# Pairs of gathered rows dealt apart over the turns of a PEER layer, with another order in the first and the last turn

### What is the reference?

```python
def peer_ffn(h, lp):
    q = (h @ lp['peer_wq']).reshape(b, t, PEER_HEADS, PEER_DQ)
    s1 = jnp.einsum('bthd,hkd->bthk', q[..., :half], keys[0]).astype(jnp.float32)
    s2 = jnp.einsum('bthd,hkd->bthk', q[..., half:], keys[1]).astype(jnp.float32)
    v1, i1 = lax.top_k(s1, PEER_TOPK)
    v2, i2 = lax.top_k(s2, PEER_TOPK)
    ...
    gates = jax.nn.softmax(top_s, axis=-1)
    ...
    def one_block(args):
        xb, eb, gb = args
        act = jnp.einsum('td,ted->te', xb, u_tab[eb]).astype(jnp.float32)
        act = jax.nn.gelu(act, approximate=False) * gb
        return jnp.einsum('te,ted->td', act.astype(xb.dtype), v_tab[eb])
```

### Which lines change?

- Which pairs a turn does now stands in two lists, one for dots (`DEALT`) and one for row sums (`SUMMED`): four in turn 0, five in turn 30, one in the last, and six in the others. One more dot in turns 3, 6, ..., 24, and one more sum in the turn after each of those.
- GpSimd gathers U rows one pair ahead of V rows.
- The loops over turns on ScalarE and VectorE are written out.
- Turn 0 has another order: the first dot before the first addition, the second addition before the second low part of V, the second dot and the second sum.
- The last turn: its second and third low parts of V are made in the turn before; the load of the gate row and of the last tile's residual is issued at its start; the multiplication with the gate row (`last_tile_gated`) stands before the low parts of units 4 and 5.
- End of choosing: key scores go in after 2 of a query's 16 matmuls, not after 8; two low parts of the first turn's U move from GpSimd to VectorE; the places of the gathered rows are worked out after the third round of marks.

```diff
 ROWS = SUPER + XROWS
-SEVEN = (18, 21, 24, 27)
-LAST = {}
-for _s in range(min(SEVEN), NS):
-    _p = _s * ROWS + sum(_s > v for v in SEVEN) - (_s == NS - 1)
-    LAST[_s] = range(_p, min(_p + ROWS + (_s in SEVEN) - (_s == NS - 2), NS * ROWS))
-assert LAST[NS - 1][0] % ROWS == SUPER - 1 and LAST[NS - 1][-1] == NS * ROWS - 1
+EXTRA = range(3, 25, 3)
+DEALT, SUMMED = [], []
+for _s in range(NS):
+    for _rows, _more in ((DEALT, _s in EXTRA), (SUMMED, _s - 1 in EXTRA)):
+        _p = _rows[-1].stop if _rows else 0
+        _rows.append(range(_p, min(_p + ROWS + _more - 2 * (_s == 0) - (_s == NS - 2), NS * ROWS)))
+assert DEALT[NS - 1] == SUMMED[NS - 1] == range(NS * ROWS - 1, NS * ROWS)
 GT = 32
...
                         for k in range(KT):
-                            if k == KT // 2:
+                            if k == 2:
                                 key_scores(*scores)
...
                     pool.tensor_tensor(xl[:], h2T[:, :, 0:DTOK], xh[:].bitcast(f32), ALU.subtract).then_inc(s_xl, 1)
-                    for j in range(SUPER):
+                    for j in range(GROUP):
                         u_low(pool, 0, j)
...
                             top16([(sc[:, t, j, :], s2[:, t, j, :], vv[:, j, t, :], ii[:, j, t, :]) for t in range(LT)])
+                        if isinstance(m, int) and m == PH - 1:
+                            dve.wait_ge(s_ul, GROUP)
+                            u_low(dve, 0, GROUP)
                         for at0, r0, r1, width in ((0, 0, CROWS, TOPK), (CROWS * TOPK, CROWS, TOPK, CTAIL)):
...
                     rows_of_input()
-                    with dve.Fori(1, PH) as m:
+                    with dve.Fori(1, PH - 1) as m:
                         choose(m)
+                    choose(PH - 1)
                     dve.drain().then_inc(s_pairs, 1)
-                    dve.scalar_tensor_tensor(ef, pairs[:, DT - 1, 0, :], float(NKEYS), pairs[:, DT - 1, 1, :], ALU.mult, ALU.add)
-                    dve.drain()
-                    dve.tensor_scalar(eu, ef, KSCALE, None, ALU.mult)
-                    dve.drain().then_inc(s_ef, 1)
-                    dve.scalar_tensor_tensor(ef, pairs[:, DT, 0, :], float(NKEYS), pairs[:, DT, 1, :], ALU.mult, ALU.add)
-                    dve.tensor_copy(gate[:, :, 0:SUPER], pairs[:, DT, 2, :].rearrange("p (n e) -> p n e", e=SUPER))
-                    dve.drain()
-                    dve.tensor_scalar(eidx[:, :, 0:SUPER], ef.rearrange("p (n e) -> p n e", e=SUPER), KSCALE, None, ALU.mult)
+                    u_low(dve, 0, GROUP + 1)
+                    def places():
+                        dve.scalar_tensor_tensor(ef, pairs[:, DT - 1, 0, :], float(NKEYS), pairs[:, DT - 1, 1, :], ALU.mult, ALU.add)
+                        dve.drain()
+                        dve.tensor_scalar(eu, ef, KSCALE, None, ALU.mult)
+                        dve.drain().then_inc(s_ef, 1)
+                        dve.scalar_tensor_tensor(ef, pairs[:, DT, 0, :], float(NKEYS), pairs[:, DT, 1, :], ALU.mult, ALU.add)
+                        dve.tensor_copy(gate[:, :, 0:SUPER], pairs[:, DT, 2, :].rearrange("p (n e) -> p n e", e=SUPER))
+                        dve.drain()
+                        dve.tensor_scalar(eidx[:, :, 0:SUPER], ef.rearrange("p (n e) -> p n e", e=SUPER), KSCALE, None, ALU.mult)
                     dve.wait_ge(s_prev, 1)
...
                         marks(n)
+                        if n == 2:
+                            places()
                         if n in (11, 26):
...
             assert xl_at + 2 * ROW + 8 * P + 108 * LT <= 4 * ROW
-            ending = lambda s: isinstance(s, int) and s in LAST
             HALVES = [slice(0, D // 2), slice(D // 2, D)]
...
-                    def turn(s, more, more2, extra=lambda i: None):
+                    def turn(s, more, more2, extra=lambda: None):
...
                         sp.wait_ge(s_po, KT * s + 4); v_unit(sp, s, 5)
-                        extra(0)
                         if more:
...
                         sp.wait_ge(s_po, KT * s + 8); v_unit(sp, s, 7)
-                        extra(1)
+                        extra()
                         if more:
...
-                    def end_loads(i):
-                        if i == 0:
-                            sp.dma_start(g2row[:], vec_dram[3:4, :].partition_broadcast(P)).then_inc(s_back[0], 16)
-                            residual(LT - 1)
-                        else:
-                            residual(0)
-                            for j in range(2):
-                                sp.dma_start(ln2[:, j, :], lnv[2 + j:3 + j, :].partition_broadcast(P)).then_inc(s_back[1], 16)
-                            for t in range(1, LT - 1):
-                                residual(t)
+                    def end_loads():
+                        residual(0)
+                        for j in range(2):
+                            sp.dma_start(ln2[:, j, :], lnv[2 + j:3 + j, :].partition_broadcast(P)).then_inc(s_back[1], 16)
+                        for t in range(1, LT - 1):
+                            residual(t)
                     sp.wait_ge(s_pa, SUPER * NS)
+                    sp.dma_start(g2row[:], vec_dram[3:4, :].partition_broadcast(P)).then_inc(s_back[0], 16)
+                    residual(LT - 1)
                     turn(NS - 1, False, False, end_loads)
...
+                    def u_rows(s, par, i):
+                        pool.wait_ge(s_udone, ROWS * s + i + 1)
+                        pool.sem_inc(s_passed)
+                        rows(peer_u, Ub, (ROWS * par + i) % 2, s_u, par, i)
+                    def v_rows(s, par, i):
+                        pool.wait_ge(s_vdone, ROWS * s + i + 1)
+                        pool.sem_inc(s_passed)
+                        rows(peer_v, Vb, (ROWS * par + i) % 2, s_v, par, i)
                     def turn(s, par, more):
-                        for i in range(ROWS):
-                            slot = (ROWS * par + i) % 2
-                            pool.wait_ge(s_udone, ROWS * s + i + 1)
-                            pool.sem_inc(s_passed)
-                            rows(peer_u, Ub, slot, s_u, par, i)
-                            pool.wait_ge(s_vdone, ROWS * s + i + 1)
-                            pool.sem_inc(s_passed)
-                            rows(peer_v, Vb, slot, s_v, par, i)
+                        for i in range(ROWS - 1):
+                            u_rows(s, par, i + 1)
+                            v_rows(s, par, i)
                         if more:
                             stage_in(s + 1, 1 - par)
+                            u_rows(s + 1, 1 - par, 0)
+                        v_rows(s, par, ROWS - 1)
                     stage_in(0, 0)
+                    u_rows(0, 0, 0)
                     with pool.Fori(0, NS // 2 - 1) as r:
...
                         def weigh(i):
-                            if not ending(s):
-                                weigh_dot(s, i)
-                            elif i < len(LAST[s]):
-                                weigh_dot(LAST[s][i] // ROWS, LAST[s][i] % ROWS)
+                            if i < len(DEALT[s]):
+                                weigh_dot(DEALT[s][i] // ROWS, DEALT[s][i] % ROWS)
                         if not more:
-                            v_high(act, s, 2); v_high(act, s, 3)
+                            weigh(0)
                             act.wait_ge(s_pa, SUPER * NS)
                             act.activation(eyeA[:], ident, ACT.Copy, scale=ALPHA).then_inc(s_diag, 1)
-                            weigh(0)
-                            v_high(act, s, 4); v_high(act, s, 5)
-                            weigh(1)
-                            v_high(act, s, 6); v_high(act, s, 7)
-                            weigh(2)
+                            for u in range(4, 8):
+                                v_high(act, s, u)
                             for k in range(KT):
...
                         v_high(act, s, 2); v_high(act, s, 3)
-                        if not (isinstance(s, int) and s == 0):
+                        if s:
                             u_high(act, s + 1, 1)
...
                         dense_gelu(act, s + 1, 2); keep_high(s + 1, 0); keep_high(s + 1, 1)
-                        if more2: u_high(act, s + 2, 0)
+                        if more2:
+                            u_high(act, s + 2, 0)
+                        else:
+                            v_high(act, s + 1, 2); v_high(act, s + 1, 3)
                         dense_gelu(act, s + 1, 3)
-                        weigh(5)
-                        if ending(s):
-                            weigh(6)
+                        weigh(5); weigh(6)
                     keep_high(0, 0); keep_high(0, 1)
-                    turn(0, True, True)
-                    with act.Fori(1, min(LAST)) as s:
-                        turn(s, True, True)
-                    for s in LAST:
+                    for s in range(NS):
```

(67 more changed lines are left out.)

### What did one profiled run look like?

How to read it: one execution, slowest core, us unless ns; L and a number is a source line. 1 busy time by engine, 2 the same in 40 slices (tenths; PEclk the granted TensorE clock), 3 DMA queues, 4 the chain that set the end, 5 groups by cost and what they waited for, 6 DMA issues and landing times.

```text
span 3572.5 us, 57702 instructions
## 1 busy us (share of the span) xinstructions
PE 3464.5 (97%) x20856; PEld 3077.8 (86%) x20856; DVE 2845.7 (80%) x3758; ACT 1189.6 (33%) x1911; POOL 1143.6 (32%) x988
## 2 busy tenths in 40 slices
PE   7999999999998999998899999999999999999997
PEld 3688888888886786457799999999999999999996
DVE  2556665665666425989899999999999999999998
ACT  1223323322323212117633333333333333333332
POOL 1344444444442444111222222222222323233220
PEclk9999999999999998999999999999999999999999
DMA  9443344344334532314899999999999999999996
GB/s 384 175 142 130 124 140 138 124 137 138 129 123 154 210 131 106 106 71 153 284 391 392 376 396 378 386 388 377 398 377 391 390 381 402 384 403 383 395 392 244
DMA packets 233677, 958.05 MB, mean 268 GB/s; under 512 B 23050, under 2 KB 64618, under 8 KB 158210
## 3 DMA queue, kind: packets, MB, share of 16 engines
q1 hardware_dynamic: 171730, 541.78, 41.2%
q0 software_dynamic: 55296, 402.68, 27.5%
q10 hardware_dynamic: 6576, 12.65, 1.1%
HBM read 918.06 MB, written 33.65 MB: 266 GB/s over the span
## 4 chain that ended last, share of the span: by engine, by line
PE 46%; DVE 4%; DMA 1%; issue 0%; DVEq 0%; ACT 0%; SPq 0%; ACTq 0%
PE PS L2095 8%; PE PS L2094 8%; PE PS L2096 8%; PE PS L1370 7%; PE PS L1369 7%; PE PS L1368 7%; DVE Ub L2273 1%; DVE acc_r L2283 1%; DVE VL L1360 1%; DMA xb<-x_dram 0%; DVE acc_x L2283 0%; DVE acc_d L2268 0%; DVE UL L1340 0%; DMA VR<-peer_vt 0%; DVE yst L2298 0%
## 5 line engine op out<-in xcount | busy, mean ns | idle before, releaser
L2095 PE MATMUL PS<-AL,VH 128*128 128x320 f32 x2048 | 636.9, 311 | 0.0
L1368 PE MATMUL PS<-xh,UH 128*128 128x320 f32 x2016 | 625.9, 310 | 0.0
L1369 PE MATMUL PS<-xl,UH 128*128 128x320 f32 x2016 | 623.0, 309 | 0.0
L1370 PE MATMUL PS<-xh,UL 128*128 128x320 f32 x2016 | 622.9, 309 | 0.0
L437 PE MATMUL PS<-hH,WH 128*128 128x512 f32 (+1 forms) x1312 | 479.0, 365 | 2.4 <-POOL WL L900 1.3
L438 PE MATMUL PS<-hL,WH 128*128 128x512 f32 (+1 forms) x1312 | 461.1, 351 | 0.0
L439 PE MATMUL PS<-hH,WL 128*128 128x512 f32 (+1 forms) x1312 | 460.8, 351 | 0.0
L2047 POOL DMA_INDIRECT Ub<-peer_u,stage x192 | 246.5, 1284 | 589.8 <-DVE Ub L2273 559.3
L2047 POOL DMA_INDIRECT Vb<-peer_v,stage x192 | 215.4, 1122 | 669.9 <-DVE acc_r L2283 403.4
L2095 PEld LDWEIGHTS PS<-AL,VH 128*128 128x128 f32 x2048 | 386.3, 189 | 0.2 <-issue 0.2
L1368 PEld LDWEIGHTS PS<-xh,UH 128*128 128x128 f32 x2016 | 378.7, 188 | 0.0
(11 more groups left out here) (348 smaller groups left out, 6982.9 us busy)
## 6 DMA issues: line engine op xcount, KB each, us to landing
VR<-peer_vt SPq DMA_DIRECT2D x256, 512.0 KB
UR<-peer_ut SPq DMA_DIRECT2D x126, 1024.0 KB
AW<-wada SPq DMA_DIRECT2D x128, 512.0 KB, 3.6
WR<-wseq SPq DMA_DIRECT2D x224, 256.0 KB, 2.6
wr<-wmod SPq DMA_DIRECT2D x32, 1024.0 KB, 10.1
gates_dram<-GS SPq DMA_DIRECT2D x10, 2048.0 KB, 9.0
GB<-gates_dram SPq DMA_DIRECT2D x31, 640.0 KB
oR<-wout SPq DMA_DIRECT2D x32, 512.0 KB, 3.7
```

The lines of the kernel that those rows point to most:

```text
L1368: pe.matmul(dst, high[:, j % 2, k, :], xh[:, k, :], start=(k == 0), stop=False)
L1369: pe.matmul(dst, high[:, j % 2, k, :], xl[:, k, :], start=False, stop=False)
L1370: last = pe.matmul(dst, low[:, j % 2, k, :], xh[:, k, :], start=False, stop=(k == KT - 1))
L2095: pe.matmul(low, VH[:, slot, j, cols], AL[:, :, b, :], start=False, stop=False)
```

### How fast was the old version?

| | before |
|---|---|
| median of 3 runs | 3573.08 us (3572.38 to 3575.06) |
| the profiled execution | 3574.26 us, span 3572.5 us |
| TensorE (PE) busy | 3464.5 us, 97% of the span |
| VectorE (DVE) busy | 2845.7 us, 80% |
| ScalarE (ACT) busy | 1189.6 us, 33% |
| GpSimd (POOL) busy | 1143.6 us, 32% |
| DMA | 958.05 MB, mean 268 GB/s |
| chain that ended last, by engine | PE 46%, DVE 4%, DMA 1% |

### What was predicted before the run?

From 1750 us on TensorE was taken as the limit, with VectorE under 2 us to spare in a plain turn. Gains of 5 + 4 + 6 + 3 = 18 us took 3573 to 3555 us, range 3544 to 3567.

### What happened to the run time?

The kernel now needs 3.8% more time.

The kernel after took 3707.92 us (median of 4 runs, 3704.61 to 3708.95), and the kernel before 3572.94 us in the same comparison: 135 us slower, ratio 1.0381 (95% interval 1.0369 to 1.0393).

What follows compares the result with a forecast made beforehand.

Steps and rivals of the forecast that it cites:

- So only the places where TensorE waits count: Plain turn of 57 us: TensorE busy all the time, VectorE 55.4 us, so only TensorE's waits were to matter.
- My strongest way to the other side: Eight longer pairs of turns, 2.5 us each, and a last turn without gain: near 3582 us; chance of slower 0.06.
- Seventh pairs: Turns with seven pairs: about 9 us lost over four; dealt over eight pairs of turns, half stays: gain 4 us.
- Turn 0: First turn: second addition put behind the first low part, with two pairs fewer: gain about 5 of 7.9 us waited.
- Last turn: Two dots and sums fewer on VectorE, residual asked for 6 us earlier: 6.7 us wait goes, gain 6 us.
- The new stall at that load: Last turn: low parts of V for units 4 and 5 stand behind the wait for the residual, perhaps costing 1 us.
- End of choosing: Scores come a few matmuls earlier, VectorE takes a 2.3 us low part ahead: gain 3 of 6.3 us waited.

### Why was the prediction wrong?

I forecast 3555 us (3544 to 3567), faster; it took 3708 us, 135 us more than before.

**The main cause.** GpSimd issues all gathers in one program order, each behind a wait for its own buffer. The change puts the U gather of the next pair in front of the V gather of this one. A U buffer is freed by a dot, a V buffer by a sum. In a turn in which VectorE takes dot and sum in alternation, the U gather in front must wait for a dot that comes after the sum that has long freed the V buffer. So V rows were asked for, on average, 5.2 us after their buffer was free instead of 0.9 us, and landed 9.5 us after that instead of 8.2 us; VectorE waited 152 us for them in 51 waits (102.0 + 47.4 + 2.3 us), and TensorE waited for VectorE. With only the old order of gathers put back, the kernel took 3598.7 us and not 3707.9 us. With only the new order put into the kernel before, it took 3768.4 us, 196 us more. How the loss divides between the late moment and the U gather straight in front is open in part: with the V gathers of the kernel before held back 4.5 us longer, and no U gather put in front of them, it took 3593.3 us, 21 us more. The U gather in front without the late moment was not run.

The Trainium skill, page "TensorE: Matmul & The Clock Gate", section "Architectural detail: the array is 16× 32×32, not 1× 128×128", says that TensorE's queue can take weight loads ahead of their turn, and that each of GpSimd's cores works strictly first in, first out. The trace agrees with that: GpSimd was idle for 8.14 us ahead of a U gather while the V gather behind it had a free buffer.

**The wider rule, and the second cause.** The order fits only turns in which the dots lead the sums by as many pairs as the U gathers lead the V gathers. Several combinations were run; lead means the number of pairs by which the one is ahead of the other. Lead of the gathers 1, of the dots 0: 60 to 64 us per turn. Gathers 0, dots 1: 62 to 63 us. Gathers 1, dots 2: 61 to 64 us. (The turns of the last two also hold an extra sum of 2.3 us; what shows the mismatch in them is VectorE's waits for U rows, 4.4 to 6.7 us in each.) Equal leads, both 0 or both 1: 56.1 us in plain turns. The change raises the lead of the gathers for good, but the lead of the dots only from each extra dot to the extra sum one turn later. Of the 31 intervals from turn to turn, 23 are therefore mismatched. Keeping the old order does not mend it, since then the other 8 are mismatched: this is worth 36 us (3598.7 us with the old order and the lists apart, 3562.8 us with each extra dot and its sum in the same turn). Three turns with one extra pair took 174.0 us apart and 169.4 us together, on average.

**The step of the prediction that failed** is "So only the places where TensorE waits count". I summed the waits that the change takes away and looked for new ones on VectorE alone, by its busy time. The new order of gathers is not in the sum at all; it was put at nothing without a reason. What it used up is the room of the V rows: the time from their landing to the sum that wants them. That was 16.2 - 9.1 = 7.1 us on average in the kernel before, but only 2.1 us for the tightest pair, and under 3.6 us for a tenth of the pairs. The new order made V rows 5.6 us later (14.7 and not 9.1 us after their buffer was free). My strongest way to the other side, eight longer pairs of turns that overfill VectorE at 2.5 us each, was not what happened either: turns without any extra work took 60 to 63 us in place of 56.1 us.

**Seventh pairs, forecast a gain of 4 us.** I expected half of the old loss to stay with the dots and sums dealt apart over eight pairs of turns. Dealt apart they lost, for a reason that I had not given: 36 us more than together, by the waits for rows above. With the old order of gathers and each extra dot and sum in the same turn, the stretch of turns took 1747.8 us against 1748.5 us; the extra pairs cost 8 x 1.0 = 8 us, about what the four of before cost (4 x 2.4 = 10).

**Turn 0, forecast a gain of 5 us** from the second addition of output tiles put earlier. It brought nothing. With the old order of gathers and the lists together, the first three intervals took 55.8 + 57.4 + 54.9 = 168.1 us, and in the kernel before 56.4 + 54.4 + 56.1 = 166.9 us. The 6.2 us wait for the second addition became 1.7 us, but waits of 1.7, 3.1 and 1.4 us at the first addition, the third addition and a low part of U stand beside it, and so does the 3.7 us wait for the first gated tiles that both kernels have: 11.7 us in all with the old order of gathers put back, 11.6 us before. The wait moved. (The second addition of before also stood behind two dots and two row sums, and not behind one of each as I had read.)

**Last turn, forecast a gain of 6 us** from two dots and two sums fewer and an earlier load of the residual. Right in size. From the last gated tiles to the end it took 67.5 us in the kernel after and 66.8 us with the old order of gathers and the lists together, 72.5 us before. TensorE's wait of 6.7 us shrank to 1.5 and 0.7 us. The load can have had little part in it: in the kernel before VectorE had stood idle for it for 0.28 us only, and not been held by it as I wrote. The new stall at that load, for which I took off 1 us, did not come; instead a wait of 3.4 and 2.4 us for the LayerNorm's vectors, for which TensorE did not wait before, gave a part back.

**End of choosing, forecast a gain of 3 us** from earlier key scores. Right in kind, twice the size: 5.9 us (408.7 to 402.8 us). TensorE's step behind the last choice began 6.6 us earlier, and its wait there went from 6.3 to 0.4 us.

**TensorE's clock** was not in the sum. In the turns of the kernel after, the same matmuls were busy for 47 us more at a mean granted clock of 0.97 (97 us at the lower level, 10 us before), and 109 us were idle, against 16 us. Of 142 us lost in the turns a third is thus clock.

### What carries over to other kernels?

When two streams of loads share one issuing engine, each behind a wait for its own buffer, write their issues down in the order in which the consumer frees the buffers. Issuing one stream "ahead" holds the other back, unless the consumer also runs that stream ahead by as much, in every turn. Check it by the room of each load: time from freed buffer to use, less time to ask and to land (here 16.2 - 9.1 us on average, but 2.1 us for the tightest pair, and the tight ones count). An engine that is a third busy can still hold up the whole kernel by what it waits for.

### What was not expected of the hardware?

- The loss sets in late and is then steep. With V rows asked for 4.5 us later, VectorE waited for them for 68 us, most of it in turns that had as much to spare, and the kernel lost 21 us. With the rows coming 3.5 us later still, VectorE waited for 240 us, and the kernel lost another 175 us.
- A gather issued straight behind another one takes GpSimd longer: the V gathers' mean was 1.12 us in the kernel before, where 9 stood within 0.5 us behind a U gather, and 1.75 us with the new order alone, where 191 did. U gathers likewise: 1.28 us before, and 1.84 us with the V gathers held back, where 160 of the 192 U gathers stood within 0.5 us behind a V gather. Single gathers took up to 3.1 us. Why was not tried.
- Rows asked for behind another 1 MB on the same queue landed later: 9.9 us after the ask with the new order alone, and not 7.8 us as with the V gathers held back. Of these 2.1 us, 1.7 passed before the first packet (5.5 and 3.8 us after the ask), and GpSimd's own instruction was 0.5 us longer. The Trainium skill, page "DMA: Bandwidth & Descriptors", section "Two DMAs through the same engine are not ordered", says that within one queue of one DMA engine descriptors start in order. The later first packet agrees with that; no run here separates it from GpSimd's longer instruction.
